# Later groups load their weight blocks from a packed copy in DRAM that the first group writes

## The chip, the cores and the metric

One core of a Trainium2 chip runs the program. Its engines are TensorE (PE), VectorE (DVE), ScalarE (ACT), GpSimd (POOL) and SyncE (SP); 16 DMA engines carry all transfers of the core. The metric is the device time of one execution in microseconds (us).

## The reference

One step of an encoder layer for 1,024 prompt rows and 32 sample rows of width 1,024, in f32. Each row goes through `mixer_inputs` (one product with `w_in`, cut into the inputs of an indexer, a sparse attention, a gated linear attention and two gates), both attentions, `branch_merge` (`w_pa`, `w_pb`, the gates, `w_out`), a layer norm, and `peer`:

```python
q = (h @ w_pq).reshape(n, P_HEADS, 2, P_HALF)
s1 = jnp.einsum('nhd,hkd->nhk', q[:, :, 0], pk1)
s2 = jnp.einsum('nhd,hkd->nhk', q[:, :, 1], pk2)
...
ue = pu[e]
ve = pv[e]
a = jax.nn.gelu(jnp.einsum('nhkd,nd->nhk', ue, h), approximate=False)
return jnp.einsum('nhk,nhkd->nd', g * a, ve)
```

For each row, 8 heads choose 16 experts each out of 16,384; the 128 chosen rows of `pu` and of `pv`, 4 KB each, are gathered from DRAM.

## The kernel before, in words

The rows lie in nine tiles: eight of 128 prompt rows and one of 32 sample rows. `SETS` (L48) puts them into four groups: tiles 0 and 1, 2 and 3, 4 and 5, and 6 to 8. Every group needs all weights once, so every weight is read from DRAM four times.

`whole_plan` (L359) writes out one order of steps. All engines walk it, and each issues its own part of every step, in that order. First come the mixer and the queries of group 0 (`mixer`, L267; `queries`, L256) with nothing beside them. Then come ten periods (`period`, L316). In period p TensorE and VectorE work through the experts: `u` steps (128 gathers of U rows of tile p by GpSimd, L777, each followed by a dot product on VectorE, L1711) and `v` steps (gathers of V rows of tile p - 1, L787, with matmuls into `acc`, L1050). The mixer and the queries of groups 1 to 3 are side work: `parts` (L340) deals them out over periods 0 to 5 by the weights that `load_of` (L275) gives, and `beside` (L143) puts them between the `u` and `v` steps. There are 6 buffers for U rows and 8 for V rows (`RU`, `RV`, L57); a gather waits until its buffer is free.

A mixer has stages. Project and linear attention use the blocks `z` (8 of them, in group 0 only 6, since its rows need no indexer queries `iq0` and `iq1`), `viw`, `q`, `k`, `gv` and `gr`; attention uses none; combine uses 24 blocks `mg` and 8 blocks `out`; the queries use 16 blocks `qy`. That is 71 blocks in group 0 and 73 in each other group (`weight_turns`, L406, numbers them in the order of the plan).

A block is a tile of 128 partitions: 8 runs of 128 columns of a weight matrix, 128 x 8 x 128 f32 or 512 KB. In DRAM a matrix has its rows whole, so a block's 128 columns of one row are a run of 512 B, and a partition takes 8 such runs from 8 rows (the `z` blocks `ik` and `a0` to `a3` take 256 B runs). `viw` has 4 columns more, and `qy` brings 64 KB of keys (`pkT`, L677) behind its 512 KB. The tile `w_blocks` has three slots (`WSLOTS`, L62); block n goes to slot n modulo 3. SyncE issues the loads (`load`, L644), up to two blocks ahead of the block that a step uses (L759 to L762). Before it loads block n it waits until the step that used block n - 3 is done (L648, L649; for a query block that is the step `ks`, which multiplies by the keys, L1016, and comes after the next block's product). SyncE also issues all other plain loads and stores in the same order. TensorE waits for a block with a semaphore per slot (`weights`, L806) and uses it in `feature_rows` (L814) or `token_rows` (L820).

GpSimd does nothing but gathers (L768 to L794). Its first gather waits for the first picked experts (L772).

Of the kernel before, what the change touches and what calls it, by code (L numbers as in the profile page):

```python
# [5 lines left out]
F32 = mybir.dt.float32  # L6
# [5 lines left out]
P = 128  # L12
D = 1024
KD = D // P
# [9 lines left out]
IH, ID = 4, 64  # L24
# [23 lines left out]
SETS = [[0, 1], [2, 3], [4, 5], [6, 7, 8]]  # L48
# [13 lines left out]
WSLOTS = 3  # L62
# [101 lines left out]
def tokens_of(t, i):  # L164

    return [(c, 32 * c + i if t < SAMPLE else 8 * c + i) for c in range(QUADS)]
# [239 lines left out]
def weight_turns(plan):  # L406

    turn, at = {}, []
    for s in plan:
        for i in range(blocks_of(s)):  # L410
            turn[s, i] = len(at)
            at.append((s, i))
    return turn, at
# [42 lines left out]
def streaming_step(nc, io):  # L456
# [4 lines left out]
    block_turn, blocks = weight_turns(plan)  # L461
# [30 lines left out]
    state_step, parts, n, m = {}, {}, 0, 0  # L492
# [24 lines left out]
    def v_through(t, i):  # L517
        return max(nv[t, tk] for _, tk in tokens_of(t, i)) + 1

    def made_by(step, i=0):  # L520
        return number[step, i] + 1
# [4 lines left out]
    def block_done(n):  # L526

        s, i = blocks[n]
        if s[0] == "qy":
            return made_by(("ks",) + s[1:])  # L530
        if s[0] == "mg":
            return made_by(s[:3] + (s[3] + (s[3] == 2),))
        return made_by(s)

    with ExitStack() as ctx:
        def sb(name, shape, dt=F32):
            return ctx.enter_context(nc.sbuf_tensor(name, shape, dt))

        def sem(name):
            return ctx.enter_context(nc.semaphore(name))  # L540
# [12 lines left out]
        wts = sb("w_blocks", [P, WSLOTS, (KD + 1) * P])  # L553
# [10 lines left out]
        def area(at, *shape):  # L564
# [49 lines left out]
            "const_in", "const_set", "x_in", "angles_in", "ps_ready", "act_free", "dve_free", "w_in0", "w_in1", "w_in2", "kv_out",  # L614
            "gla_out", "sample_in", "s0_in", "rows_in", "ln1_in", "ln2_in"))
        w_in = [w0, w1, w2]
        (soft_step, gdiff, gexp, gla_step, u_part, gr_sig, sq_done, ob_done, pair_ready, pair_free, relu_done, round_step, mx_done,
         p_ready, pt_ready, pt_free, vl_done, po_free, oa_ready, sg_done, mix_done, root1_asked, root1_given, ln1_step, h_ready, spread) = (
            sem(n) for n in (
# [8 lines left out]
            "dot_done", "gelu_done", "w_done", "w_turned", "w_kept", "w_set", "v_used", "acc_read", "y_step", "y_ready", "y_out",  # L628
            "root2_asked", "root2_given", "head_picked"))

        landed, signalled = {}, [0] * WSLOTS
        for n, (s, i) in enumerate(blocks):
            signalled[n % WSLOTS] += 32 if (s[0] == "z" and s[2] not in ("k", "iq0", "iq1")) or s[0] in ("viw", "qy") or s[0] == "mg" and s[3] == 2 else 16
            landed[n] = signalled[n % WSLOTS]

        with nc.Block() as block:
            @block.sync
            def _(sp):
# [5 lines left out]
                def load(n):  # L644
                    s, i = blocks[n]
                    x = n % WSLOTS
                    w = wts[:, x, 0:KD * P].rearrange("p (k n) -> p k n", k=KD)
                    if n >= WSLOTS:  # L648
                        sp.wait_ge(ps_ready, block_done(n - WSLOTS))  # L649
                    if s[0] == "z" and s[2] == "ik":  # L650
                        for half in range(2):
                            sp.dma_start(w[:, :, half * ID:(half + 1) * ID], wv[:, :, C_IK:C_IK + ID]).then_inc(w_in[x], 16)
                    elif s[0] == "z" and s[2] in ("k", "iq0", "iq1"):
                        c = {"k": C_AK, "iq0": C_IQ, "iq1": C_IQ + P}[s[2]]
                        sp.dma_start(w, wv[:, :, c:c + P]).then_inc(w_in[x], 16)
                    elif s[0] == "z":
                        for kv in range(KV):
                            c = (kv * GROUP + int(s[2][1])) * HD
                            sp.dma_start(w[:, :, kv * HD:(kv + 1) * HD], wv[:, :, c:c + HD]).then_inc(w_in[x], 16)
                    elif s[0] == "viw":  # L660
                        w = wts[:, x, 0:KD * (P + IH)].rearrange("p (k n) -> p k n", k=KD)
                        sp.dma_start(w[:, :, 0:P], wv[:, :, C_AV:C_AV + P]).then_inc(w_in[x], 16)
                        sp.dma_start(w[:, :, P:P + IH], wv[:, :, C_IW:C_IW + IH]).then_inc(w_in[x], 16)
                    elif s[0] in COL:
                        c = COL[s[0]] + s[2] * P
                        sp.dma_start(w, wv[:, :, c:c + P]).then_inc(w_in[x], 16)
                    elif s[0] == "mg" and s[3] < 2:
                        c = C_GATE + s[3] * D + s[2] * P
                        sp.dma_start(w, wv[:, :, c:c + P]).then_inc(w_in[x], 16)
                    elif s[0] == "mg":  # L670
                        sp.dma_start(w[:, 0:4, :], pav[:, :, s[2] * P:(s[2] + 1) * P]).then_inc(w_in[x], 16)
                        sp.dma_start(w[:, 4:8, :], pbv[:, :, s[2] * P:(s[2] + 1) * P]).then_inc(w_in[x], 16)
                    elif s[0] == "out":
                        sp.dma_start(w, wov[:, :, s[2] * P:(s[2] + 1) * P]).then_inc(w_in[x], 16)
                    else:
                        sp.dma_start(w, wqv[:, :, s[2] * P:(s[2] + 1) * P]).then_inc(w_in[x], 16)
                        sp.dma_start(wts[:, x, KD * P:], io["pkT"][:, s[2], :]).then_inc(w_in[x], 16)  # L677
# [63 lines left out]
                for s in plan:  # L741
                    if s[0] == "load":
                        tokens(s[1])
                        if s[1] == 0:
                            for _ in range(2):
                                load(ahead)
                                ahead += 1
                            constants_in()
                    elif s[0] == "kout":
                        keys_out(s[1])  # L750
                    elif s[0] == "sf" and s[2] == SAMPLE:
                        states_out(s[1])
                    elif s[0] == "rows":
                        rows(s[1])
                        if s[1] == 0:
                            later_in()
                    elif s[0] == "ystore":
                        store(s[1])
                    for i in range(blocks_of(s)):  # L759
                        while ahead < len(blocks) and ahead <= block_turn[s, i] + WSLOTS - 1:  # L760
                            load(ahead)
                            ahead += 1  # L762
# [4 lines left out]
            @block.gpsimd  # L767
            def _(pool):  # L768
                def u_row(t, k):
                    n = nu[t, k]  # L770
                    if t == 0 and k % PK == 0:
                        pool.wait_ge(head_picked, k // PK + 1)  # L772
                    elif k == 0:
                        pool.wait_ge(picked, t + 1)
                    if n >= RU:
                        pool.wait_ge(dot_done, n - RU + 1)
                    pool.indirect_dma_start(out=U[:, n % RU, :], out_offset=None, in_=io["pu"],  # L777
                                            in_offset=bass.IndirectOffsetOnAxis(ap=expert[:, t % 3, k:k + 1], axis=0)).then_inc(u_in[n % RU], 16)

                def v_rows(t, i):  # L780
                    if i == 0:
                        pool.wait_ge(e_copied, t + 1)
                    for c, tk in tokens_of(t, i):
                        n = nv[t, tk]
                        if n >= RV:
                            pool.wait_ge(v_used, n - RV + 1)
                        pool.indirect_dma_start(out=VR[:, n % RV, :], out_offset=None, in_=io["pv"],  # L787
                                                in_offset=bass.IndirectOffsetOnAxis(ap=eT[:, t % 4, tk:tk + 1], axis=0)).then_inc(v_in[n % RV], 16)

                for s in plan:  # L790
                    if s[0] == "u":
                        u_row(*s[1:])
                    elif s[0] == "v":
                        v_rows(*s[1:])  # L794
# [1054 lines left out]
```

## Time and profile before

| | us |
|---|---|
| median of 3 runs | 4391.38 (4390.62 to 4428.46) |
| profiled execution, its own time | 4401.72 |
| its span | 4399.9 |
| mean granted TensorE clock | 0.724 of full speed |
| busy: PE, DVE, ACT, POOL | 2682.6, 2563.9, 502.4, 2381.4 |

A busy share of the whole span is a mean over stages with different limits. "Chain" is the chain of work that ended last, followed back from the end through what released each step. In a line of waits, the engine and line on the left stood idle until what stands right of the arrow was done: us in total, times, longest. In a line of windows come: the stretch in us from the span's start, its length, the busy us and instruction counts of PE, PE's weight loads, DVE, ACT and POOL, the granted clock, the busy share of the 16 DMA engines, and GB/s. In the line of slices each digit is the busy share in tenths of a fortieth of the span, 110 us. In the queues' lines come packets, MB, and the time of the packets as a share of 16 engines' span. A piece of the chain has its start, its length and what it was; a DMA's piece runs from its issue to its landing, or from the last thing that held it.

### The profile page before, as it was taken

What the parts mean: (1) busy time and instruction counts of PE and PEld (TensorE: products, weight loads), DVE (VectorE), ACT (ScalarE), POOL (GpSimd) and SP (SyncE); (2) the same over time, 40 slices, a digit from 0 to 9 for tenths busy, and PEclk for the clock granted to TensorE, in tenths of its full rate; (3) what the DMA queues carried; (4) which work ended last, traced back from release to release, by engine and by line L of the source; (5) the groups of instructions that cost most, each with busy time, mean ns of one, the idle gap of its engine ahead of it and who ended that gap; (6) DMA issues with size and microseconds to landing.
All of it is one profiled execution on the core that took longest, in us unless ns stands there. A gap on an engine that the chain in (4) does not pass through costs nothing.

```text
span 4399.9 us, 37714 instructions
## 1 busy us (share of the span) xinstructions
PE 2682.6 (61%) x12614; PEld 1629.5 (37%) x12614; DVE 2563.9 (58%) x5983; ACT 502.4 (11%) x1153; POOL 2381.4 (54%) x2116
## 2 busy tenths in 40 slices
PE   8897075787637668876466667878762233232444
PEld 6686054466414334664233333446540000000000
DVE  2216979724595995326767998443678554554311
ACT  2301012300001112100002112210100000000000
POOL 0000544535565675445564766544766777777774
PEclk8698576689867776887777676679885556565666
DMA  4254587889989997799897998678997999999997
GB/s 100 61 160 113 195 246 230 302 282 322 329 301 304 339 352 270 266 311 328 301 319 261 346 358 291 232 273 290 354 354 283 357 375 375 364 363 358 389 374 289
DMA packets 661902, 1288.91 MB, mean 293 GB/s; under 512 B 94400, under 2 KB 387712, under 8 KB 661712
## 3 DMA queue, kind: packets, MB, share of 16 engines
q0 software_dynamic: 304128, 1107.43, 68.5%
q1 hardware_dynamic: 357584, 179.07, 14.6%
q8 instruction: 104, 1.70, 0.2%
q14 instruction: 86, 0.70, 0.0%
HBM read 1280.13 MB, written 6.20 MB: 292 GB/s over the span
## 4 chain that ended last, share of the span: by engine, by line
PE 33%; DVE 23%; DMA 20%; POOL 14%; issue 8%; ACT 2%; SPq 1%; DVEq 0%; POOLq 0%; ACTq 0%
PE ring L814 13%; POOL v_rows L787 8%; DVE u_rows L1711 7%; PE acc L1050 7%; DMA v_rows<-in_pv,expert_by_token 6%; POOL u_rows L777 5%; DMA w_blocks<-in_pkT 5%; PE ring L950 4%; DMA w_blocks<-in_w_in 3%; PE ring L820 3%; DVE stage L1525 3%; DVE m L1523 3%; DMA w_blocks<-in_w_pb 2%; PE turns L970 2%; DMA u_rows<-in_pu,expert 2%
## 5 line engine op out<-in xcount | busy, mean ns | idle before, releaser
L777 POOL DMA_INDIRECT u_rows<-in_pu,expert x1056 | 1223.6, 1159 | 1634.1 <-DVE dots L1711 911.8
L1711 DVE CUSTOM_DVE_ANT_0 u_rows<-u_rows,h 128x1024 f32<-128x1024 f32 x1056 | 1265.5, 1220 | 541.1 <-DMA u_rows<-in_pu,expert 525.3
L1050 PE MATMUL acc<-v_rows,columns 128*32 128x512 f32 x4224 | 796.8, 891 | 932.4 <-DMA v_rows<-in_pv,expert_by_token 931.5
L787 POOL DMA_INDIRECT v_rows<-in_pv,expert_by_token x1056 | 1157.5, 1096 | 365.4 <-issue 298.4
L814 PE MATMUL ring<-xT_sb,w_blocks 128*128 128x256 f32 (+1 forms) x3296 | 869.1, 424 | 194.7 <-DMA w_blocks<-in_pkT 105.4
L814 PEld LDWEIGHTS ring<-xT_sb,w_blocks 128*128 128x128 f32 x3296 | 683.7, 211 | 381.1 <-issue 163.2
L1050 PEld LDWEIGHTS acc<-v_rows,columns 128*32 128x32 f32 x4224 | 158.8, 141 | 1426.8 <-issue 1418.6
L1570 DVE TENSOR_TENSOR stage<-stage,ring 128x256 f32<-128x256 f32 (+1 forms) x64 | 27.4, 429 | 347.6 <-PE ring L814 347.6
L1523 DVE MAX8 m<-stage 128x8 f32<-128x384 f32 (+6 forms) x209 | 182.8, 874 | 1.3
L1525 DVE MATCH_REPLACE8 stage<-m,stage 128x384 f32<-128x384 f32 (+6 forms) x209 | 180.0, 861 | 0.0
L1545 DVE CUSTOM_DVE_ANT_0 stage<-ring,stage 128x128 f32<-128x128 f32 (+8 forms) x72 | 54.2, 753 | 205.2 <-PE ring L950 139.1
L1602 DVE MAX8 key_top<-key_scores 128x8 f32<-128x128 f32 (+1 forms) x288 | 71.2, 284 | 169.2 <-ACT key_scores L1300 130.8
L820 PE MATMUL ring<-w_blocks,stage 128*128 128x128 f32 (+1 forms) x1152 | 139.1, 283 | 20.1 <-DMA w_blocks<-in_w_out 19.0
L820 PEld LDWEIGHTS ring<-w_blocks,stage 128*128 128x128 f32 (+1 forms) x1152 | 134.7, 190 | 31.2 <-issue 28.1
L970 PE MATMUL turns<-V,stage 128*128 128x64 f32 x576 | 114.9, 356 | 48.4 <-ACT stage L1241 48.3
L970 PEld LDWEIGHTS turns<-V,stage 128*128 128x128 f32 x576 | 104.3, 266 | 82.5 <-ACT stage L1241 68.4
L897 PE MATMUL ring<-stage 32*128 32x128 f32 x264 | 88.7, 468 | 56.8 <-DVE stage L1419 28.6
L950 PE MATMUL ring<-kT,aqT 64*128 64x512 f32 (+3 forms) x192 | 119.1, 750 | 5.9 <-issue 4.2
L1029 PE MATMUL turns<-ident_sb,expert_f 128*128 128x128 f32 (+1 forms) x9 | 4.0, 440 | 181.3 <-DVE weight L1660 179.5
L1324 ACT COPY columns<-weight_by_token 128x16 f32<-128x16 f32 x66 | 13.4, 217 | 746.5 <-PE acc L1050 746.2
L820 PE MATMUL ring<-w_blocks,xT_sb 128*128 128x128 f32 (+3 forms) x720 | 88.8, 284 | 8.4 <-DMA w_blocks<-in_w_in 8.4
L820 PEld LDWEIGHTS ring<-w_blocks,xT_sb 128*128 128x128 f32 (+1 forms) x720 | 86.3, 190 | 18.0 <-issue 15.6
(198 smaller groups left out, 2558.3 us busy)
## 6 DMA issues: line engine op xcount, KB each, us to landing
w_blocks<-in_w_in SPq DMA_DIRECT2D x142, 512.0 KB
w_blocks<-in_w_pq SPq DMA_DIRECT2D x64, 512.0 KB
u_rows<-in_pu,expert POOLq DMA_INDIRECT x1056, 6.5
v_rows<-in_pv,expert_by_token POOLq DMA_INDIRECT x1056, 6.5
w_blocks<-in_w_out SPq DMA_DIRECT2D x32, 512.0 KB
w_blocks<-in_w_in SPq DMA_DIRECT2D x40, 256.0 KB
w_blocks<-in_w_pa SPq DMA_DIRECT2D x32, 256.0 KB
w_blocks<-in_w_pb SPq DMA_DIRECT2D x32, 256.0 KB
```

Source lines behind the costliest of these rows:

```text
L777: pool.indirect_dma_start(out=U[:, n % RU, :], out_offset=None, in_=io["pu"], in_offset=bass.IndirectOffsetOnAxis(ap=expert[:, t % 3, k:k ...
L787: pool.indirect_dma_start(out=VR[:, n % RV, :], out_offset=None, in_=io["pv"], in_offset=bass.IndirectOffsetOnAxis(ap=eT[:, t % 4, tk:tk + ...
L814: last = pe.matmul(out[:, 0:N], w[:, kk, :], rhs[:, kk, 0:N], start=(kk == 0), stop=(kk == kn - 1))
L820: last = pe.matmul(out[0:ROWS[t], j * width:(j + 1) * width], lhs[:, kk, loc(t)], w[:, kk, 0:width], start=(kk == 0), stop=(kk == KD - 1))
L897: last = pe.matmul(ps[:, i * P:(i + 1) * P], kl[GC * i:GC * (i + 1), j, :], gv[GC * i:GC * (i + 1), h % 2, j, :], start=True, stop=True)
L950: last = pe.matmul(pairs[0:R, n % 2, a:b], l[base:base + HD, :], keys[base:base + HD, a:b], start=True, stop=True)
L970: last = pe.matmul(po[0:R, m % 2, :], prT[0:b - a, valued[s] % 2, (c % 4) * P:(c % 4) * P + R], vals[0:b - a, c, (h // GROUP) * HD:(h // G ...
L1050: last = pe.matmul(acc[TS * c:TS * (c + 1), half * 512:(half + 1) * 512], cols[:, x, c, a:a + TS], VR[:, n % RV, half * 512:(half + 1) * 5 ...
L1523: mix.add(dve.max(best, x))
L1525: mix.add(dve.match_replace(x, best, x, GONE))
L1602: link.add(dve.max(values(x)[:, lo:lo + 8], work(x)))
L1711: dve.tensor_tensor_reduce(U[:, n % RU, :], U[:, n % RU, :], h1[:, home(t), :], 1.0, 0.0, ALU.mult, ALU.add, dots[:, t % 2, k:k + 1]).then ...
```

## The change

While group 0 runs, GpSimd copies each of its 71 blocks from its slot to a DRAM buffer `packed_weights`, once the block has landed. The copy has the layout of the slot: 128 rows, of which the block's 4,096 B (`viw` 4,224 B, `qy` 4,608 B with the keys) are one run. The loads of groups 1 to 3 take a block that has such a copy from there with one DMA, in runs of that length; `iq0` and `iq1`, which group 0 does not have, are loaded as before. SyncE waits for a slot's copy before it overwrites the slot (semaphores `w_out`), and for a block's copy before it loads from it. In GpSimd's program the 71 copies stand ahead of all gathers.

```diff
+        w_out = [sem(f"w_out{j}") for j in range(WSLOTS)]
...
+        packed = nc.dram_tensor("packed_weights", [len(blocks) // len(SETS), P, (KD + 1) * P], F32, kind="Internal").ap()
+        kept = {s[:1] + s[2:]: n for n, (s, _) in enumerate(blocks) if s[1] == 0}
+        stores, stored = [0] * WSLOTS, {}
+        for n in kept.values():
+            stores[n % WSLOTS] += 16
+            stored[n] = stores[n % WSLOTS]
+
+        def kept_as(n):
+
+            s = blocks[n][0]
+            return kept.get(s[:1] + s[2:]) if s[1] else None
+
+        def width_of(n):
+            return {"viw": KD * (P + IH), "qy": (KD + 1) * P}.get(blocks[n][0][0], KD * P)
...
-            signalled[n % WSLOTS] += 32 if (s[0] == "z" and s[2] not in ("k", "iq0", "iq1")) or s[0] in ("viw", "qy") or s[0] == "mg" and s[3] == 2 else 16
+            signalled[n % WSLOTS] += 16 if kept_as(n) is not None else 32 if (s[0] == "z" and s[2] not in ("k", "iq0", "iq1")) or s[0] in ("viw", "qy") or s[0] == "mg" and s[3] == 2 else 16
...
                     if n >= WSLOTS:
                         sp.wait_ge(ps_ready, block_done(n - WSLOTS))
+                        if n - WSLOTS in stored:
+                            sp.wait_ge(w_out[x], stored[n - WSLOTS])
+                    m = kept_as(n)
+                    if m is not None:
+                        sp.wait_ge(w_out[m % WSLOTS], stored[m])
+                        sp.dma_start(wts[:, x, 0:width_of(n)], packed[m][:, 0:width_of(n)]).then_inc(w_in[x], 16)
+                        return
...
+                for n in sorted(stored):
+                    x = n % WSLOTS
+                    pool.wait_ge(w_in[x], landed[n])
+                    pool.dma_start(packed[n][:, 0:width_of(n)], wts[:, x, 0:width_of(n)]).then_inc(w_out[x], 16)
                 for s in plan:
                     if s[0] == "u":
                         u_row(*s[1:])
```

## Rows read from the trace of the kernel before

**Rows 1.** The page's slices: busy share of the DMA engines.

```profile
DMA  4254587889989997799897998678997999999997
```

**Rows 2.** The page's chain that ended last, by engine and by line.

```profile
PE 33%; DVE 23%; DMA 20%; POOL 14%; issue 8%; ACT 2%; SPq 1%; DVEq 0%; POOLq 0%; ACTq 0%
PE ring L814 13%; POOL v_rows L787 8%; DVE u_rows L1711 7%; PE acc L1050 7%; DMA v_rows<-in_pv,expert_by_token 6%; POOL u_rows L777 5%; DMA w_blocks<-in_pkT 5%; PE ring L950 4%; DMA w_blocks<-in_w_in 3%; PE ring L820 3%; DVE stage L1525 3%; DVE m L1523 3%; DMA w_blocks<-in_w_pb 2%; PE turns L970 2%; DMA u_rows<-in_pu,expert 2%
```

**Rows 3.** TensorE's waits on DMAs from 441 to 3303 us, then from 551 to 821 us.

```profile
PE acc L1050 <- DMA v_rows<-in_pv,expert_by_token: 243.7, 40, 20.0
PE ring L814 <- DMA w_blocks<-in_pkT: 103.5, 22, 13.1
PE ring L814 <- DMA w_blocks<-in_w_in: 65.6, 20, 5.8
PE ring L814 <- DMA w_blocks<-in_w_pb: 22.2, 6, 7.5
PE ring L820 <- DMA w_blocks<-in_w_out: 19.0, 6, 7.3
PE ring L820 <- DMA w_blocks<-in_w_in: 8.4, 3, 6.0
...
PE ring L814 <- DMA w_blocks<-in_w_in: 4.1, 2, 2.2
```

**Rows 4.** Windows cut at the first and last use of the groups' weight blocks.

```profile
14.00:222.00 208.00, 179.57 (x776) 143.62 (x776) 55.34 (x160) 65.24 (x166) 0.00 (x0) 0.74 0.27 75
222.00:337.00 115.00, 113.71 (x640) 102.78 (x640) 13.09 (x31) 8.94 (x19) 0.00 (x0) 0.98 0.55 156
337.00:441.00 104.00, 70.53 (x337) 61.07 (x336) 68.37 (x361) 15.75 (x39) 0.00 (x0) 0.85 0.39 108
...
551.00:821.00 270.00, 173.13 (x736) 133.79 (x735) 232.71 (x492) 52.78 (x106) 120.93 (x106) 0.72 0.80 256
...
895.00:1069.00 174.00, 142.17 (x776) 113.52 (x772) 50.90 (x97) 9.14 (x21) 70.92 (x66) 0.90 0.89 296
1069.00:1219.00 150.00, 99.12 (x490) 70.07 (x490) 96.19 (x320) 13.54 (x37) 86.80 (x81) 0.84 0.94 335
...
1346.00:1667.00 321.00, 232.62 (x1082) 142.71 (x1081) 258.92 (x477) 53.17 (x104) 191.03 (x178) 0.76 0.95 337
...
1806.00:1985.00 179.00, 147.16 (x789) 116.20 (x787) 59.45 (x118) 13.78 (x27) 80.51 (x72) 0.90 0.88 303
1985.00:2136.00 151.00, 101.39 (x481) 73.32 (x484) 96.96 (x322) 13.91 (x38) 83.06 (x76) 0.81 0.96 334
...
2259.00:2679.00 420.00, 291.47 (x1317) 169.54 (x1321) 338.46 (x551) 62.62 (x133) 262.41 (x235) 0.74 0.92 325
...
2923.00:3120.00 197.00, 169.78 (x936) 125.63 (x938) 61.33 (x119) 9.58 (x21) 98.16 (x86) 0.94 0.89 305
3120.00:3303.00 183.00, 123.89 (x573) 77.76 (x565) 137.96 (x467) 19.91 (x59) 119.17 (x107) 0.81 0.98 352
```

**Rows 5.** The page's DMA queues: q0 GpSimd's gathers, q1 SyncE's loads and stores.

```profile
q0 software_dynamic: 304128, 1107.43, 68.5%
q1 hardware_dynamic: 357584, 179.07, 14.6%
```

**Rows 6.** Pieces of the chain in order of time: start, length, what.

```profile
378.35 4.22 DMA w_blocks<-in_pkT
...
441.51 4.44 DMA u_rows<-in_pu,expert
...
898.75 10.45 DMA w_blocks<-in_w_in
...
1009.67 16.20 DMA w_blocks<-in_w_out
...
1102.03 19.11 DMA w_blocks<-in_pkT
```

**Rows 7.** DMA issues: out<-in, count, KB each, median us from issue to landing.

```profile
h<-in_x_p SPq DMA_DIRECT2D x8, 512.0 KB, 6.8
```

**Rows 8.** The page's costliest groups: GpSimd's gathers of U rows.

```profile
L777 POOL DMA_INDIRECT u_rows<-in_pu,expert x1056 | 1223.6, 1159 | 1634.1 <-DVE dots L1711 911.8
```

## The prediction

> **What bounds the kernel now.** I read the slices first: from about 550 us to the end the 16 DMA engines are mostly 80 to 99% busy, before that they are half idle [rows 1]. So a byte moved later costs time, a byte moved in the first 441 us mostly doesn't. Second, the chain: DMA has 20% of it, and weight blocks alone, in the three largest `w_blocks` entries, 10% [rows 2]. Third, TensorE's waits between 441 and 3303 us, where the later groups' work lies: 103.5 + 65.6 + 22.2 + 19.0 + 8.4 = 218.7 us on weight blocks, 243.7 us on V rows [rows 3]. Fourth, the windows, cut at the first and last use of each group's blocks [rows 4]: the combine stages (895, 1806, 2923 us; 32 blocks each) run at a DMA share of 0.88 to 0.89 with TensorE busy 142 of 174 us, the query stages (1069, 1985, 3120 us; 16 blocks) at 0.94 to 0.98, the two later project-and-linear stages (1346, 2259 us) at 0.95 and 0.92, the first (551 us) at 0.80. The reader is to see a kernel that is held by the DMA engines there, and that loses in addition whenever TensorE, which takes its work in program order, stands before a block that is late: then V buffers stay full, the gathers stop, and the share falls below 0.95.
>
> Why blocks are late is in the chain's own pieces: in the first group, with no gathers about, a block lands 4.22 us after its issue; beside gathers it takes 10.45, 16.20, 19.11 us [rows 6]. A load of the same 512 KB in 4 KB rows, x into `h`, mostly made beside gathers, has a median of 6.8 us [rows 7].
>
> The Trainium skill ("DMA: Bandwidth & Descriptors", section on queues, rings and completion order) says that each engine takes turns between queues packet by packet. By that a block in 512 B packets pays one gather packet for each of them, and in 4 KB packets an eighth as many turns; the three durations beside gathers agree with it.
>
> **The change, part by part.** *Reloads.* Per later group 71 of 73 blocks come from the packed buffer (the two indexer query blocks stay as they are), 213 in all. The price of a byte: the weights' queue moved 179.07 MB in 14.6% of 4399.9 us, 3.59 us per MB; the gathers' queue, in 4 KB packets, 1107.43 MB in 68.5%, 2.72 us per MB [rows 5]. The weights' queue holds some 256 B and 4 KB runs too, so 0.87 us per MB is the difference of two mixtures; no row has a weight block in 4 KB runs. Bounds: nothing saved, or all that the table has; I take 0.87, since the gathers' packets are what the new loads look like. A block of 0.524 MB then costs 0.46 us less of all 16 engines, a query block (0.59 MB) 0.51. Combine stage: 32 x 0.46 = 14.6 us; query stage: 16 x 0.51 = 8.2; project and linear: 23 x 0.46 = 10.5. Together 33 us per group, 100 us in three.
>
> What that is worth is read by stage: DMA time (length x share), less the saving, over the share that such a stage can reach. 0.95 to 0.98 is reached now [rows 4].
> - Combine at 895: 174 x 0.89 = 154.9, less 14.6 = 140.3, at 0.95 = 148: 26 us less. At 1806: 157.5 less 14.6, 150: 28 less. At 2923: 175.3 less 14.6, 169: 28 less. TensorE must give up its waits for this. Of the 218.7 us, 103.5 stand at the keys that end a query block, so 115 are left for combine and projections. I take 22 each, between the bare saving over the present share (14.6 / 0.89 = 16) and 27: 66.
> - Query at 1069: 141 less 8.2, at 0.95 = 140: 10 less. At 1985 and 3120, at their present 0.96 and 0.98: 8.5 and 8.4. Sum 27.
> - Linear at 1346 and 2259: 10.5 each at the present share = 11 and 11. At 551 the share is 0.80, VectorE is busy 233 of 270 us and TensorE waits 4.1 us on `w_in` blocks: I take 2. Sum 24.
> Gain: 66 + 27 + 24 = 117 us. What is late next in these stages is the V rows, by the DMA engines themselves.
>
> *Stores.* 71 blocks, 38.3 MB, at 2.72 us per MB 104 us of DMA time, all before the first gather at 441 us. They are issued by GpSimd, idle until then; one issue is priced by a gather's, 1.16 us [rows 8]. Behind the 71 waits GpSimd has only the gathers, the first of which waits for the picks of 441 us, after the last query block has landed, so nothing queues behind them. The cover is thinnest in the first group's merge and output stage, 222 to 337 us: 115 x 0.55 = 63 us now, plus 32 x 0.524 x 2.72 = 46, is 109 of 115. At 0.95 that just fits; at the weights' 3.59 it is 123, over 0.95 = 130, 15 us lost. I take 6. In the queries (337 to 441 us) the share is only 0.39, but a load ends each step's wait (the 4.22 us piece is on the chain), and the store of the block before takes up to 1.4 us of the same engines: 0 to 16 x 1.4 = 22 us, I take 8. In the projections of the first group (208 us for 23 blocks) nothing.
>
> *The added waits.* SyncE, before it loads into a slot, also waits for that slot's store; behind it in its queue are the next loads and the small outputs. In the merge and output stage TensorE takes 115 / 32 = 3.6 us a block, so a slot turns over in 10.8 us; 4.2 of it is the load, 6.6 are left for the store, which runs beside the use of the block. A gather of 512 KB from an idle start takes 4.44 us with its issue [rows 6]: it fits, with 2 us over. The reloads' own wait on the stores is over hundreds of us before. Cost 0; bounds in the rivals. Before 441 us nothing is gained, so below nothing is excluded.
>
> Sum: 117 - 14 = 103 us. The profiled execution took 4401.7 us (span 4399.9): 4299. The median of the runs shown, 4391.4, lies 10 us below it; with the same difference 4288.
>
> **The rivals.**
> - *All the waits go.* Blocks land in some 7 us, TensorE has the next block in hand, the combine stages reach 0.98 (88 us in three), the queries 0.99 (39), the linear stages 0.95 to 0.98 (40), and the stores cost nothing: 167 us, 4224. For it: the 218.7 us are there. Against: only one stage reaches 0.98 now.
> - *The waits only change places.* A weight packet of 4 KB takes as much from the gathers in one turn as eight took before; TensorE gets its block and then waits for V rows instead (243.7 us already). The combine stages keep their lengths and only the stages at 0.94 and more shrink: 8.2 x 3 + 10.5 = 35, less 14: 4370. Against: in the combine stages engines have idle time now.
> - *512 B runs cost no more per byte.* Then the reloads save no DMA time: the combine stages go to 0.95 of what they move now (11 + 13 + 12), the first query stage gains 2, less 14: 24 us, 4367. Against: the two queue rows, for: they are mixtures. The Trainium skill ("DMA: Bandwidth & Descriptors", specifications) puts the least transfer for line rate at 512 B, which is this case. The trace's 3.59 against 2.72 us per MB speaks against that, though not for weight rows alone.
> - *The change doesn't do what it says:* the packed rows go out in short packets all the same. No gain, 14 lost: 4405. Against: gathers and weights already differ in mean packet, 3.6 KB against 0.5 KB [rows 5].
> - *Slower: stores hold the slots.* Place: the first group's 32 merge and output blocks and 16 query blocks. From a store of 6.6 us on, each further us costs a third of a us per block. If it took 19.1 us, the longest of the blocks' own pieces in [rows 6], a slot would turn in 23.3 us, 7.8 per block: 32 x 4.2 + 16 x 3.5 = 190 us lost, 117 gained later: 4464. The gain is used up at a store of some 15 us. For it: nothing shows a 512 KB store. Against: 4.44 us for as many bytes.
>
> **How the numbers follow.** Forecast 0.59 (own range 4255 to 4335), all waits go 0.15, waits change places 0.10, no price by run length 0.07, slots held 0.05, short packets 0.04. A measurement of this kernel can tell about 1%, 44 us, from no change: below 4347 counts as faster, above 4435 as slower. Faster holds nearly all of the first two and a quarter of the next two: 0.77; slower 0.04, most of the held slots; the rest 0.19. The range runs from the end of the first rival, 4222, to just past the middle cases, 4372; it leaves out the last two cases and tails.
>
> **What would show it.** Right: the weights' queue has under half its packets, and its share falls by 2 to 3 points though its bytes grow by the stores on the other queue (38 MB, 9,088 packets of 4 KB more there). TensorE's waits on `w_blocks` after 441 us fall below 80 us, those on V rows rise by less. The combine stages last about 150 us, the queries 140. The first use of a second group's block stays at 551 us, within 25. Wrong: that first use comes 50 us or more later (slots), or the stages keep their lengths with V rows in the weights' place, or they keep their packets' price per MB.

## The result and the profile after

The changed kernel takes 4226.73 us (median of 4 runs, 4206.63 to 4233.61), the kernel before 4401.12 us in the runs that go with it (4 runs, 4390.62 to 4428.46). The ratio is 0.9587, 95% interval 0.9529 to 0.9645: 4.1% less time, where 2.3% (103 us) was forecast. On the 4391.4 us from which the prediction counted, the ratio makes 4210 us, 12 us below its range. The direction held, and blocks do land sooner so that TensorE stops waiting for them; the size of the largest term did not hold.

The windows of the changed kernel, cut like [rows 4] at the first and last use of the groups' blocks (columns as there):

```profile
228.00:343.00 115.00, 113.54 (x640) 102.57 (x639) 13.51 (x32) 8.72 (x18) 16.47 (x31) 0.98 0.94 294
343.00:460.00 117.00, 77.17 (x336) 65.69 (x336) 68.19 (x361) 15.75 (x39) 7.97 (x15) 0.81 0.54 175
...
569.00:837.00 268.00, 174.67 (x731) 134.96 (x729) 232.51 (x492) 52.08 (x105) 121.31 (x106) 0.71 0.75 258
...
913.00:1045.00 132.00, 129.91 (x772) 104.53 (x768) 51.30 (x99) 9.15 (x21) 71.50 (x66) 1.00 0.97 371
1045.00:1171.00 126.00, 95.14 (x493) 67.73 (x493) 94.47 (x318) 13.98 (x39) 87.72 (x78) 0.89 1.01 395
...
1298.00:1606.00 308.00, 225.06 (x1081) 139.20 (x1081) 261.06 (x481) 53.28 (x104) 191.03 (x179) 0.77 0.93 354
...
1743.00:1879.00 136.00, 132.54 (x785) 105.86 (x785) 60.06 (x118) 13.77 (x27) 77.41 (x68) 0.99 0.96 370
1879.00:2008.00 129.00, 95.38 (x474) 66.53 (x472) 96.18 (x320) 13.43 (x37) 84.19 (x78) 0.88 1.00 389
...
2133.00:2550.00 417.00, 284.80 (x1315) 161.88 (x1314) 338.95 (x551) 62.41 (x132) 261.92 (x234) 0.73 0.88 327
...
2788.00:2947.00 159.00, 158.19 (x936) 119.74 (x936) 61.24 (x118) 9.58 (x21) 98.75 (x86) 1.00 0.98 379
2947.00:3112.00 165.00, 116.81 (x578) 70.45 (x569) 133.87 (x452) 19.97 (x59) 115.98 (x105) 0.84 0.97 377
3112.00:4227.00 1115.00, 388.76 (x1760) 76.43 (x1759) 521.42 (x1082) 24.52 (x58) 807.74 (x734) 0.59 0.93 349
```

Read them against [rows 4], stage by stage. The three combine stages (913, 1743, 2788 us) went from 174, 179, 197 to 132, 136, 159 us: 123 us, about 70% of the 173 us by which the span fell. TensorE is now busy 129.91 of 132 us there. The query stages (1045, 1879, 2947 us) went from 150, 151, 183 to 126, 129, 165: 64 us; their DMA share is 0.97 to 1.01 at up to 395 GB/s (the profile's shares can come out a little above 1; read them as full). The project-and-linear stages gave 2, 13 and 3 us, the stretches between the stages 4 us together. Against that, the second group starts 18 us late (569 against 551 us), and the last stretch, gathers alone, is longer: 1115 us, where 4400 less 3303 was 1097.

The profile of the kernel before has long combine stages: two kernels below whose combine blocks load as before show 532 and 540 us for the three, where it shows 551. Against those the combine stages gain 106 to 113 us.

TensorE's waits on DMAs in the changed kernel from 569 to 3112 us, the stretch that answers to the first part of [rows 3]:

```profile
PE acc L1078 <- DMA v_rows<-in_pv,expert_by_token: 276.7, 53, 14.6
...
PE ring L842 <- DMA w_blocks<-packed_weights: 33.7, 22, 3.9
```

218.7 us of waits for blocks became 33.7 us; the waits for V rows grew by 33 us (243.7 to 276.7). The queues after, to be held against [rows 5], and the issues of blocks and copies with the median us from issue to landing at the end:

```profile
q0 software_dynamic: 314352, 1145.73, 73.0%
q1 hardware_dynamic: 140720, 179.06, 12.4%
...
w_blocks<-packed_weights SPq DMA_DIRECT2D x162, 512.0 KB, 6.8
packed_weights<-w_blocks POOLq DMA_DIRECT2D x54, 512.0 KB, 4.8
w_blocks<-packed_weights SPq DMA_DIRECT2D x48, 576.0 KB, 7.0
...
packed_weights<-w_blocks POOLq DMA_DIRECT2D x16, 576.0 KB, 4.4
```

The weights' queue moves the same 179 MB in 140,720 packets in place of 357,584, at 12.4% x 4227.3 / 179.06 = 2.93 us per MB in place of 3.59. The gathers' queue has 10,224 packets more, the copies: their 9,088 rows and 16 packets of 4 B for each copy.

How soon the pieces of a block land beside the gathers, between 560 and 3300 us, minimum, median and maximum, as far as the profile can tell the landings: first in the kernel that makes the copies but loads the later groups as before (stores only, below), then in the changed kernel.

```profile
DMA to landing us min/median/max: 2.8/9.5/31.0
...
DMA to landing us min/median/max: 3.1/6.9/16.2
```

The pieces of 10 to 19 us in [rows 6] stood on the chain, so they are late ones and not the usual ones; the median fell by 2.6 us and the longest by 15. Without gathers and copies beside them, from 225 to 330 us in group 0, the run length makes hardly any difference. With the weight matrices' own rows (copy made before the launch, below), then with long runs (copy for all groups):

```profile
DMA to landing us min/median/max: 3.6/3.8/4.6
...
DMA to landing us min/median/max: 3.2/3.5/4.5
```

So short runs are late because of the gathers beside them, and not by themselves.

How did the first combine stage save 42 us, if its waits were smaller than that? TensorE's groups in the first combine stage, before (895 to 1069 us), with mean ns of one and the idle time ahead of them:

```profile
L814 PE MATMUL ring<-xT_sb,w_blocks 128*128 128x256 f32 x256 | 64.9, 415 | 16.7 <-DMA w_blocks<-in_w_in 16.7
L820 PE MATMUL ring<-w_blocks,stage 128*128 128x128 f32 x256 | 32.1, 290 | 9.6 <-DMA w_blocks<-in_w_out 9.6
L814 PE MATMUL ring<-oaT,w_blocks 128*128 128x256 f32 x64 | 17.2, 417 | 5.5 <-DMA w_blocks<-in_w_pb 5.5
```

and after (913 to 1045 us):

```profile
L842 PE MATMUL ring<-xT_sb,w_blocks 128*128 128x256 f32 x256 | 57.6, 382 | 0.6 <-DMA w_blocks<-packed_weights 0.6
L848 PE MATMUL ring<-w_blocks,stage 128*128 128x128 f32 x256 | 29.4, 276 | 0.0
...
L842 PE MATMUL ring<-oaT,w_blocks 128*128 128x256 f32 x64 | 15.4, 384 | 1.0 <-DMA w_blocks<-packed_weights 1.0
```

The idle time, 31.8 us, is nearly gone, and the same matmuls are also quicker on average: 415 to 382 ns, 290 to 276 ns. The view by source line has the minimum, median and maximum in ns. Before, then after:

```profile
L814 PE MATMUL ring<-xT_sb,w_blocks x256: 379/379/796, 895.0 to 1016.2; 128*128 128x256 f32 x128
...
L842 PE MATMUL ring<-xT_sb,w_blocks x256: 379/379/792, 913.4 to 1005.2; 128*128 128x256 f32 x128
```

Median and maximum are alike in both kernels; what differs is how many matmuls are slow: of some 256, 37 last over 1.2 times the median before, 5 after. The granted clock was 0.90 of full speed over the stage and is 1.00 now, so before it stood for part of the stage at the lower of TensorE's two levels (1.2 and 2.4 GHz). Two windows of the kernel before, inside that stage (columns as in [rows 4]):

```profile
908.00:915.00 7.00, 5.76 (x14) 4.54 (x15) 0.83 (x2) 0.00 (x0) 2.57 (x2) 0.54 1.09 345
...
1048.00:1058.00 10.00, 4.52 (x21) 4.55 (x22) 0.00 (x0) 0.00 (x0) 3.51 (x4) 0.52 1.05 390
```

The trace of the kernel before has five such falls in the stage, at 908, 946, 953, 977 and 1048 us. Each came while TensorE stood in one of its five longest waits for a block there, or just after it (waits from 906, 941, 951, 973 and 1046 us, of 3.6 to 7.3 us). In the changed kernel no wait for a block lasts over 0.6 us there, and the clock does not fall after 914 us. TensorE's busy time fell from 142.17 to 129.91 us. 30 us of waits and 12 us of busy time are the 42 us.

### The profile page after: what moved, and what is told of

It is laid out like the page before. It is cut to its first block, busy times and chain, and to the rows that moved or that the text cites. A ratio compares the mean times of both kernels' runs of the same rounds, so it can differ in the third digit from the quotient of the medians.

```text
span 4227.3 us, 37978 instructions
## 1 busy us (share of the span) xinstructions
PE 2624.5 (62%) x12614; PEld 1582.6 (37%) x12614; DVE 2565.5 (61%) x5983; ACT 502.4 (12%) x1153; POOL 2434.2 (58%) x2187
## 3 DMA queue, kind: packets, MB, share of 16 engines
q1 hardware_dynamic: 140720, 179.06, 12.4%
## 4 chain that ended last, share of the span: by engine, by line
PE 35%; DVE 24%; POOL 16%; DMA 14%; issue 9%; ACT 2%; SPq 0%; DVEq 0%; POOLq 0%; ACTq 0%
PE ring L842 14%; POOL v_rows L811 9%; DMA v_rows<-in_pv,expert_by_token 9%; PE acc L1078 8%; DVE u_rows L1739 7%; POOL u_rows L801 6%; PE ring L978 4%; PE ring L848 3%; DVE stage L1553 3%; DVE m L1551 2%; DMA u_rows<-in_pu,expert 2%; DMA w_blocks<-packed_weights 2%; PE turns L998 2%; PE ring L988 1%; DVE one_hot L1717 1%
## 5 line engine op out<-in xcount | busy, mean ns | idle before, releaser
L1078 PE MATMUL acc<-v_rows,columns 128*32 128x512 f32 x4224 | 810.1, 906 | 985.8 <-DMA v_rows<-in_pv,expert_by_token 980.7
L811 POOL DMA_INDIRECT v_rows<-in_pv,expert_by_token x1056 | 1170.3, 1108 | 360.8 <-issue 297.6
L842 PE MATMUL ring<-xT_sb,w_blocks 128*128 128x256 f32 (+1 forms) x3296 | 828.0, 410 | 66.5 <-DMA w_blocks<-packed_weights 32.2
L842 PEld LDWEIGHTS ring<-xT_sb,w_blocks 128*128 128x128 f32 x3296 | 658.5, 203 | 239.8 <-issue 87.8
L817 POOL DMA_DIRECT2D packed_weights<-w_blocks x71 | 37.9, 534 | 397.9 <-DMA w_blocks<-in_w_in 196.0
L925 PEld LDWEIGHTS ring<-stage 32*128 32x128 f32 x264 | 55.8, 287 | 96.9 <-PE ring L925 32.2
```

What stands on the lines that cost most here:

```text
L842: last = pe.matmul(out[:, 0:N], w[:, kk, :], rhs[:, kk, 0:N], start=(kk == 0), stop=(kk == kn - 1))
L925: last = pe.matmul(ps[:, i * P:(i + 1) * P], kl[GC * i:GC * (i + 1), j, :], gv[GC * i:GC * (i + 1), h % 2, j, :], start=True, stop=True)
L1078: last = pe.matmul(acc[TS * c:TS * (c + 1), half * 512:(half + 1) * 512], cols[:, x, c, a:a + TS], VR[:, n % RV, half * 512:(half + 1) * 5 ...
```

## The experiments

The lengths in this table are from the start of the first matmul with a stage's weight blocks to the end of the last (in the queries the products with the keys left out), summed over groups 1 to 3; "first dot" is the start of the first dot product on VectorE, which ends the part that has no gathers beside it. Each is from one profiled execution; the ratios to the kernel before are from timed runs.

| kernel | first dot, us | combine, us | query, us | ratio (95% interval) |
|---|---|---|---|---|
| before | 446.1 | 550.6 | 413.5 | 1 |
| changed | 464.6 | 426.4 | 339.5 | 0.9587 (0.9529 to 0.9645) |
| stores only | 456.6 | 532.3 | 411.4 | 1.0021 (1.0001 to 1.0042) |
| copy made before the launch | 449.1 | 426.2 | 336.0 | 0.9569 (0.9538 to 0.9600) |
| runs of 512 B | 460.8 | 536.5 | 429.6 | 1.0023 (0.9996 to 1.0049) |
| two slots | 571.7 | 518.9 | 566.8 | 1.0561 (1.0529 to 1.0594) |
| combine only | 446.7 | 425.5 | 419.6 | 0.9757 (0.9735 to 0.9779) |
| query only | 452.2 | 539.7 | 336.3 | 0.9857 (0.9833 to 0.9880) |
| runs of 2 KB | 455.1 | 449.0 | 365.6 | 0.9676 (0.9652 to 0.9699) |
| runs of 1 KB | 458.4 | 489.4 | 383.5 | 0.9850 (0.9818 to 0.9881) |
| copy for all groups | 443.5 | 425.4 | 335.8 | 0.9578 (0.9546 to 0.9611) |

The theory after the result: what counts is the number of turns that a block's packets take against gather packets, because it sets when the block lands and so how long TensorE stands. Its rival: what counts is the DMA engines' time per byte.

**Stores only.** The later groups load as before.

```diff
-            return kept.get(s[:1] + s[2:]) if s[1] else None
+            return None
```

> Group 0 writes its copies, the later groups load from the weight matrices as before. If the 18.5 us by which the first dot product comes later (446.1 to 464.6 us) are the stores', that shift is there again and nothing else: 4391 + 18 = 4410, ratio 1.004, combine stages 174, 179, 197 us. Rival, the shift has another cause: 446 us, ratio 1.000.

The first dot product is 10.5 us late, not 18.5, and the ratio is 1.0021. So the stores cost about 10 us; the ratio lies between the two expectations. The rest of the 18.5 us in the changed kernel's one profile is left open: over this kernel and the others that copy all 71 blocks with three slots, single profiles have the first dot product at 455.1 to 464.6 us (the table has them). The combine stages, expected unchanged, came out at 163, 180 and 189 us with their loads as before; that is how far single profiles differ. The stores' place is the query stage of group 0, which took 69.2 us before and takes 78.3 us here. The merge and output stage, in which the copies push the DMA share highest, loses nothing:

```profile
224.00:339.00 115.00, 113.62 (x640) 102.50 (x640) 13.47 (x32) 8.71 (x18) 16.16 (x31) 0.99 0.95 293
353.00:431.00 78.00, 68.76 (x312) 59.24 (x313) 39.72 (x224) 10.80 (x29) 6.93 (x13) 0.93 0.62 199
```

In the changed kernel the chain shows how the queries lose. Its pieces from 343 to 460 us that end a wait for a block:

```profile
367.05 3.90 DMA w_blocks<-in_pkT
...
375.66 6.03 DMA w_blocks<-in_pkT
...
388.00 3.93 DMA w_blocks<-in_pkT
...
396.65 5.43 DMA w_blocks<-in_pkT
...
412.34 7.45 DMA w_blocks<-in_pkT
```

Where the load and a copy of another block meet, the load takes 5.4 to 7.5 us in place of some 4 [rows 6]: the three long pieces each have a copy issued within 0.6 us of them. The added wait itself shows in SyncE's waits, 46 times and 97.1 us in all:

```profile
SPq L668 <- DMA packed_weights<-w_blocks: 97.1, 46, 3.7
```

73.7 us of it stand in the merge and output stage, which is as long as before (114.8 against 114.7 us): the loads are issued later and still land before TensorE is there.

**Copy made before the launch.** The host lays the 71 blocks out as an input; no stores, no waits on them. It moves that work out of the measured time.

```diff
-        packed = nc.dram_tensor("packed_weights", ...)
+        packed = io["packed"]
...
-                            sp.wait_ge(w_out[x], stored[n - WSLOTS])
...
-                    pool.dma_start(packed[n]..., wts[:, x, ...]).then_inc(w_out[x], 16)
```

> The packed copy is an input of the program, laid out before the launch; no stores and no waits on them, the reloads of groups 1 to 3 as in the changed kernel. If the stores cost the shift, the first dot product is back at 446 us and the rest is that of the changed kernel: 4227 - 18 = 4209, ratio to before 0.955. Rival: it stays at 464 us and 0.959.

0.9569 against 0.9587, with overlapping intervals; the first dot product is back at 449.1 us and the stages are those of the changed kernel. By the ratios the stores cost 8 us, by the first dot products of single profiles 10 to 15 us, at the edge of what can be told apart.

**Runs of 512 B.** One DMA for each reload (two with `viw` and `qy`), from a fresh copy, but with gaps.

```diff
+        RUN = 128
+        packed = nc.dram_tensor("packed_weights", [..., P, KD * P // RUN, 2 * RUN], F32, kind="Internal").ap()
...
+                        sp.dma_start(wts[:, x, 0:KD * P].rearrange("p (a r) -> p a r", r=RUN), packed[m][:, :, 0:RUN]).then_inc(w_in[x], 16)
```

> As the changed kernel, but the copy has a gap of 512 B after every 512 B, so a reload is one DMA in runs of 512 B again (and so is a store). If the run length is the cause, the combine stages are back at 174, 179, 197 us, TensorE waits some 200 us for blocks, and with longer stores the ratio is 1.01 (4430 us). Rival, a fresh compact copy and one DMA for each block are the cause: combine stages at 131 to 140 us, ratio 0.96 to 0.97.

Nothing is left of the gain in time, and 536.5 us of combine lie within what kernels with unchanged combine loads show (532 to 551). TensorE's waits on blocks from 560 to 3320 us are those of the kernel before, 219.6 us in all:

```profile
PE ring L848 <- DMA w_blocks<-packed_ends: 115.5, 25, 13.0
PE ring L848 <- DMA w_blocks<-packed_weights: 79.5, 22, 8.5
PE ring L854 <- DMA w_blocks<-packed_weights: 24.6, 8, 6.8
```

So in the combine stages it is the run's length, not the copy, its place or the number of DMAs. A query block still comes with two DMAs here, the keys by themselves, so for the queries this run leaves the number of DMAs open.

**Runs of 2 KB and of 1 KB.** The same with `RUN = 512` and `RUN = 256`.

> Copies in runs of 2 KB with gaps of 2 KB. A block is 16 packets for each engine in place of 64 (512 B) or 8 (4 KB). If a packet's turn against a gather packet sets the landing, blocks land some 2 us later than the changed kernel's 6.8 us, about the time in which TensorE uses two blocks (8.2 us): combine 135 to 140 us, ratio 0.96 to 0.965. If it was the whole run in one piece that counts, combine stays above 155 us.

> Runs of 1 KB, 32 packets for each engine and block. By turns a block lands 10 to 12 us after its issue, longer than the 8.2 us in which TensorE uses two blocks, so about half of the waits remain: combine 145 to 155 us, ratio 0.975 to 0.985.

Both came out at the slow end of their expectations or just past it (first combine stage 140.5 and 155.9 us, ratios 0.9676 and 0.9850). Between the kernels the price of a byte on the weights' queue is 14.3% x 4425.8 / 179.06 = 3.53 us per MB with 512 B, then 3.16, 3.09 and 2.93 with 1, 2 and 4 KB. The waits of TensorE on reloaded blocks are 219.6, 131.8, 78.5 and 33.7 us. From 1 KB to 4 KB the price falls by 0.23 us per MB, on the queue's 179 MB some 42 us; the time falls by 0.0263 x 4400 = 116 us, the waits by 98. From 512 B to 1 KB the three lie too close to tell them apart (66 us of price, 76 of time, 88 of waits); from 1 KB to 2 KB it is 13 us of price, 77 of time and 53 of waits. That step decides: time follows the waits and not the price. Of the 78.5 us with 2 KB, 59.5 are at the keys' own DMA, so in the queries the last step, to 4 KB, holds the second DMA as well as the run's length.

That the landing is set by turns is borne out by the packets' own records in the traces. In the half microseconds of the three combine stages in which both queues start packets of 256 B or more, there are at the median 0.85 gather packets for one weight packet in the kernel before, and 0.86, 0.88, 0.97 and 1.08 with copies in runs of 512 B, 1, 2 and 4 KB: about one for one, whatever the weight packet's length. A miss within it: with 1 KB the reloads land after a median of 8.3 us as with 2 KB, where 10 to 12 were expected. The late ones differ, 17.1 us at most against 11.2. With 1 KB, then with 2 KB:

```profile
DMA to landing us min/median/max: 3.4/8.3/17.1
...
DMA to landing us min/median/max: 3.7/8.3/11.2
```

The window of the first combine stage with 2 KB (columns as in [rows 4]):

```profile
902.00:1043.00 141.00, 131.84 (x772) 105.24 (x769) 51.30 (x100) 9.14 (x21) 72.27 (x67) 0.99 0.93 351
```

And with 1 KB:

```profile
908.00:1064.00 156.00, 137.12 (x772) 109.69 (x775) 51.22 (x98) 9.14 (x21) 68.38 (x65) 0.95 0.90 323
```

The granted clock goes up with the run: 0.94 with 512 B, then 0.95, 0.99, 1.00.

**Two slots.** All of the change, but `WSLOTS = 2`, so that waits come back while the price stays.

```diff
-WSLOTS = 3
+WSLOTS = 2
```

> The changed kernel with two slots for weight blocks in place of three: same runs, same price per byte, but a load is issued one block later. Theory (the gain is that TensorE no longer waits): a slot turns over in 4.1 us of use and 7 us of load, 5.5 us per block, the combine stages go back to some 175 us and most of the gain is lost, ratio 0.99 to 1.01. Rival (the gain is the lower DMA time per byte, the waits only filled idle time): the combine stages stay below 145 us, ratio 0.96 to 0.97.

Neither theory gave 1.056. The three combine stages are at 159, 171 and 189 us (518.9 in all), so 93 of the 124 us are lost although a byte on the weights' queue costs about what it costs in the changed kernel (3.04 against 2.93 us per MB):

```profile
1025.00:1185.00 160.00, 138.44 (x776) 108.11 (x776) 51.20 (x98) 9.13 (x21) 70.05 (x66) 0.96 0.85 317
1974.00:2145.00 171.00, 143.51 (x793) 110.52 (x797) 59.67 (x120) 13.75 (x27) 79.63 (x72) 0.94 0.85 315
3139.00:3328.00 189.00, 168.40 (x939) 123.13 (x939) 61.33 (x119) 9.56 (x21) 97.50 (x85) 0.95 0.86 317
```

TensorE's waits for blocks in these stages are 65.7 us in place of 2.5, and its busy time is 30 us longer at a clock of 0.94 to 0.96: together the 93 us. The DMA share fell to 0.85 with it: the cheaper bytes turned into idle DMA engines. Over all stages TensorE waits 307 us for reloaded blocks, in place of 33.7. What I had not counted are the query stages, 566.8 us, and group 0 (first dot product at 571.7 us). A query block is free only after the keys' product, which comes after the next block's product, so with two slots load and use follow one another; that reading comes from the code and was not tried by itself.

**Combine only and query only.** Only `mg` and `out`, or only `qy`, are copied and reloaded.

```diff
-        kept = {s[:1] + s[2:]: n for n, (s, _) in enumerate(blocks) if s[1] == 0}
+        kept = {s[:1] + s[2:]: n for n, (s, _) in enumerate(blocks) if s[1] == 0 and s[0] in ("mg", "out")}
```

> Only the 32 merge and output blocks are copied and reloaded, the other blocks as before. If the stages' gains stand by themselves, the combine stages last 131, 136 and 159 us, the query stages stay at 131, 131 and 152 us, the first dot product is less than 6 us late, and the time falls by 43 + 43 + 38 = 124 us: ratio 0.972. Rival, a stage that ends earlier leaves its gathers to the next one: the query stages grow by 10 us or more each and the ratio is 0.98 or above.

> Only the 16 query blocks are copied and reloaded. By the stages' own gains the query stages last 104, 104 and 131 us, 27 + 27 + 20 = 74 us less, the stores make the first dot product 8 to 13 us late: some 62 us, ratio 0.986. Rival (the engines of the DMA were the limit there already, share 0.94 to 0.98, so that the shorter query stages of the changed kernel come from what combine left over): 0.993 or above.

Within what single profiles differ by, each stage gains where its own blocks changed and nowhere else: combine 425.5 us with the queries at 419.6, then queries 336.3 us with combine at 539.7. The gains, 2.4% and 1.4%, add up to 3.9% of the 4.1%. Query stages are shortened by a kernel whose combine stages are as before, so that they had lived on what combine left over is refuted. The copies of the 32 combine blocks cost nothing (first dot product at 446.7 us), those of the 16 query blocks some 6 us (452.2).

**Copy for all groups.** As with the copy made before the launch, and group 0 loads from the host's copy as well (the edit is to that kernel).

```diff
-            return kept.get(s[:1] + s[2:]) if s[1] else None
+            return kept.get(s[:1] + s[2:])
```

> As the run with the copy laid out before the launch, and group 0 loads its 71 blocks from it as well. From group 1 on nothing changes: combine 131, 136, 159 us, queries 102, 104, 131 us. In group 0 a load is quicker than 3.7 us, which matters only in its query stage, where the load ends each step's wait: up to 1 us in 16 steps, first dot product at 430 to 446 us, ratio 0.953 to 0.957. Rival (group 0 is held by TensorE and VectorE there): no change against that run, 0.957.

0.9578, no change that can be measured against 0.9569. The first dot product comes at 443.5 us, 3 us before that of the kernel before and 6 before that of the other host copy; these two load group 0 alike and differ by 3 us themselves, so a gain in group 0 is not shown. No version that I ran is measurably quicker than the changed kernel.

## Why the prediction was right and wrong

*Right.* That the reloads are cheaper and land sooner: 6.8 us, as the row of x in [rows 7] had it. The price: 0.87 us per MB was taken; the queue's packet time fell by 118 us (14.6% of 4399.9 to 12.4% of 4227.3), which laid on the 115 MB of the reloads is an estimate of 1.03. That the stores fit into the first 441 us: taken at 14 us, measured as 10.5 us with the stores alone, 9 of it in the queries and none of the 6 us put on the merge and output stage; that the sum came near is in part luck. That the merge and output stage of group 0 would just hold its copies at a share of 0.95: 0.94 and 0.95, with no loss. That the slots' waits cost nothing there. Of the signs that were named for "right" most appeared: under half the packets, a share 2.2 points lower, waits on blocks below 80 us (33.7), V rows up by less, the second group's start within 25 us. The lengths did not: combine stages of about 150 us and queries of 140 were named, 132, 136, 159 and 126, 129, 165 came.

*The rule on turns.* The Trainium skill ("DMA: Bandwidth & Descriptors", section on queues, rings and completion order) says in effect that an engine alternates between queues packet by packet. The traces agree with it: about one gather packet to one weight packet at every run length (0.85 to 1.08), and waits of 219.6, 131.8, 78.5 and 33.7 us for 64, 32, 16 and 8 packets per engine and block. The Trainium skill ("DMA: Bandwidth & Descriptors", specifications) puts the least transfer for line rate at 512 B. Here the queue's bytes cost 3.53 us per MB with copies in 512 B and 2.93 in 4 KB, so for this case the measurement decides against that. It decides against the rival built on it too.

*Wrong.* The step that failed is the combine term: "I take 22 each, between the bare saving over the present share (14.6 / 0.89 = 16) and 27", 66 us, where the stages gave 42, 43 and 38, together 123. It took the DMA engines for the bound, gave them a ceiling of 0.95 and took 14.6 us off their time. Three things were mis-sized or missed in it. The engines reached 0.96 to 0.98 there. Their time in the stages (length x share) fell by 27, 27 and 20 us, not 14.6; part of that, in the first two, is that the shorter windows move 2.5 and 4 MB less. And TensorE's side of the stage was named as a condition but not counted: its 30 us of waits in the first stage went whole, and its busy time, which had no term at all, fell by 12 us as its clock no longer dropped, although the granted clock of 0.90 stands in [rows 4] beside the 0.98 of group 0's same stage. After the change TensorE is busy 97 to 99% of these windows, with the DMA engines at 0.96 to 0.98. Measured against the two profiles with shorter combine stages and unchanged loads, the 123 us are 106 to 113, still far above 66.

The query term was too small in the same way: 27 us forecast, 64 measured. The first two of those stages reached a share of 1.01 and 1.00 where 0.95 and 0.96 were taken, and the DMA time in the three fell by 14, 16 and 19 us where 8.2 was taken. The linear term was 24 forecast, 18 measured. Nothing was put on the last stretch, which is 18 us longer. Measured from the last product with keys to the end, it is 1094 us before, 1111 in the changed kernel, but 1107 with the stores alone, whose later loads are those of before, so I don't lay it on the reloads.

Of the rivals, "all the waits go" (0.15, 4224 us) comes nearest, but its time is near in part by luck: it had 88 us for the combine stages, 39 for the queries, 40 for the linear stages and free stores, where 123, 64, 18 and some 10 to 18 us lost came. "The waits only change places" happened to 33 of 185 us. Held slots, short packets and equal price per byte are refuted.

## What to carry to other kernels

- When a load that its consumer is waiting for shares the DMA engines with large gathers, lengthen its runs, so that it has fewer packets. Here the copy that makes this possible cost about 10 of 4400 us, as it is written while the engines are half idle. Judge it by the consumer's waits and not by the price of a byte.
- A wait of TensorE can cost more than its length. Compare the mean with the median of the matmuls behind it, and the granted clock with that of the same stage without waits.
- Do not take the share that a stage reaches now for the share that it can reach: with waits in the stage, that share is itself a result of them.

## What was not expected of the hardware

In the three combine stages the granted clock rose from 0.90, 0.90 and 0.94 to 1.00, 0.99 and 1.00 with the same matmuls, and the mean of one matmul in the first stage fell from 415 to 382 ns at the same median of 379. That the idle time ahead of them is the cause is read from where the falls stand in the first stage, at its longest waits, and from the rows of the kernels with other run lengths (the fewer the waits, the higher the clock). It was not tried by itself.

With 4 KB packets on both queues the DMA engines showed a share of 1.00 to 1.01 and 389 to 395 GB/s over whole query stages, above the 352 GB/s at 0.98 of [rows 4]. The rate as such is not new: the kernel before has 390 GB/s in the window from 1048 us shown above, 10 us long.
